# Two of three attention outputs transposed by DMA instead of by TensorE, in a two-layer hybrid encoder

## The diff under test

The Turn items of B and C go to SyncE's list instead of TensorE's, right behind the divisions of their group. SyncE waits for both halves of the division and issues four DMA transposes of 128x128 bf16 from OTM straight into OT. TensorE's four matmuls, the PSUM bank and the copy by VectorE or ScalarE go. The ring's "turned" and the merge's "ot done" now come from two DMA semaphores, one per ring buffer. A's 16 Turns per layer stay as they were.

```diff
--- before.py
+++ after.py
@@ -273,7 +273,11 @@
         for half in v.ends:
             self.put(Norm(v.gid, v.stage, v.l, half, v.acc[half], v.bn[half]))
         if 1 in v.ends:
-            self.pend.append([3 if v.stage == "A" else 2, v])
+
+            if v.stage == "A":
+                self.pend.append([3, v])
+            else:
+                self.put(Turn(v.gid, v.stage, v.l, v.p, v.g, v.m, 0, 0))
 
 
 
@@ -731,7 +735,7 @@
     s_nrm = signal("normed")
     s_turn = signal("turned")
     s_ota = signal("ot_act")
-    s_otv = signal("ot_dve")
+    s_xbar = [signal("turned_dma%d" % i, 16) for i in range(2)]
     s_gate = signal("gate")
     s_branch = signal("branch")
     s_early = signal("early_gate")
@@ -893,7 +897,7 @@
                         i.then_inc(*s_val.up(("acc", it.gid, 0)))
                 keys = [("acc", it.gid, half) for half in it.ends if half == 1 or not cells[1]]
                 i.then_inc(*s_val.up(("values", it.sid), *keys))
-            elif t is Turn:
+            elif t is Turn and it.stage == "A":
                 w.wait_ge("const")
                 w.wait_ge("normed", it.gid, 0)
                 w.wait_ge("normed", it.gid, 1)
@@ -913,7 +917,8 @@
                     if it.h == 3:
                         i.then_inc(*s_early.up(("early", it.l, it.g, it.k, 0)))
                 else:
-                    w.wait_ge("ot done", it.l, it.k)
+                    for ring in range(1 if it.k == 0 else 2):
+                        w.wait_ge("ot done", it.l, it.k, ring)
                     wb = unit_k(it.u, 512, 4, 1024)
                     for kc in (2 * it.h - 8, 2 * it.h - 7):
                         i = mm(e, PS[it.bank][:, :], wb[:, kc, :], OT[it.k][:, kc, sl(it.g)], kc == 0, kc == 3)
@@ -1033,15 +1039,12 @@
                 if it.stage != "A":
                     keys.append(("bank", base + 1, it.bn1))
                 i.then_inc(*s_exp.up(*keys))
-            elif t is Turn and it.stage != "B":
+            elif t is Turn and it.stage == "A":
                 w.wait_ge("turned", it.gid)
                 if it.l > 0:
-                    w.wait_ge("x kept", 1 if it.stage == "A" else 3)
-                if it.stage == "A":
-                    i = e.activation(out=OT[0][:, :, tl(it.m)], in_=PS[it.bank].rearrange("p (c q) -> p c q", c=4), func=AF.Copy)
-                else:
-                    i = e.activation(out=OT[2][:, it.p, sl(it.g)], in_=PS[it.bank][:, :], func=AF.Copy)
-                i.then_inc(*s_ota.up(("bank", it.bank, it.bn), ("ot done", it.l, 0 if it.stage == "A" else 2)))
+                    w.wait_ge("x kept", 1)
+                e.activation(out=OT[0][:, :, tl(it.m)], in_=PS[it.bank].rearrange("p (c q) -> p c q", c=4), func=AF.Copy).then_inc(
+                    *s_ota.up(("bank", it.bank, it.bn), ("ot done", it.l, 0, 0)))
             elif t is Late:
                 ti = (it.tn - 1) % 4
                 w.wait_ge("raw", it.l, it.g, it.k, 0)
@@ -1201,12 +1204,6 @@
                 o = o[:, it.half::2, :] if it.stage == "A" else o[:, 4 * it.half:4 * it.half + 4, :]
                 e.tensor_tensor(out=o, in0=ACV[it.acc][:, :, 0:64], in1=rcp.unsqueeze(2).to_broadcast([128, 4, 64]),
                                 op=ALU.mult).then_inc(*s_nrm.up(("normed", it.gid, it.half), ("bank", it.acc, it.bn)))
-            elif t is Turn and it.stage == "B":
-                w.wait_ge("turned", it.gid)
-                if it.l > 0:
-                    w.wait_ge("x kept", 2)
-                e.tensor_copy(out=OT[1][:, it.p, sl(it.g)], in_=PS[it.bank][:, :]).then_inc(
-                    *s_otv.up(("bank", it.bank, it.bn), ("ot done", it.l, 1)))
             elif t is Early and it.h in (3, 5):
                 part = 0 if it.h == 3 else 1
                 w.wait_ge("early", it.l, it.g, it.k, part)
@@ -1342,6 +1339,16 @@
                 if it.l > 0:
                     w.wait_ge("x kept", it.g)
                 e.dma_start(out=XTf[it.g], in_=(x_d if it.l == 0 else xs_d)[it.g]).then_inc(*s_x[it.g].up(("x", it.l, it.g)))
+            elif t is Turn and it.stage != "A":
+                k = 1 if it.stage == "B" else 2
+                w.wait_ge("normed", it.gid, 0)
+                w.wait_ge("normed", it.gid, 1)
+                if it.l > 0:
+                    w.wait_ge("x kept", k + 1)
+                for c in range(4):
+                    e.dma_start(out=OT[k][:, it.p, tl(4 * it.g + c)], in_=OTM[:, it.gid % 2, c * 128:(c + 1) * 128],
+                                transpose=True).then_inc(
+                        *s_xbar[it.gid % 2].up(("turned", it.gid), ("ot done", it.l, k, it.gid % 2)))
             elif t is StoreX:
                 for c in range(NCH):
                     w.wait_ge("xt", "m", 1, it.g, c)
```

## What the kernel has to compute

```python
def hybrid_mixer(h, w_in, b_forget, sinks, rel_table, w_branch, w_out):
    proj = jnp.einsum('bsd,de->bse', h, w_in)
    ...
    o_a = sliding_window_sink_attention(heads(qa, A_HEADS), heads(ka, A_KV_HEADS),
                                        heads(va, A_KV_HEADS), sinks)
    o_b = forgetting_attention(heads(qb, B_HEADS), heads(kb, B_HEADS), heads(vb, B_HEADS),
                               fb + b_forget)
    o_c = chunked_relpos_attention(heads(qc, C_HEADS), heads(kc, C_HEADS), heads(vc, C_HEADS),
                                   rel_table)
    branches = jnp.stack([o_a, o_b, o_c], axis=2)                          # (b,s,3,W)
    y = jnp.einsum('bskw,kwd->bskd', branches, w_branch)                  # (b,s,3,D)
    g = jax.nn.sigmoid(gates.reshape(b, s, N_BRANCH, D_MODEL))
    merged = jnp.sum(g * y, axis=2)
    return jnp.einsum('bsd,de->bse', merged, w_out)

def reference(x, c, ...):
    cond = jax.nn.silu(c)
    for l in range(DEPTH):
        mod = jnp.einsum('bd,de->be', cond, w_ada[l]) + b_ada[l]
        sh_m, sc_m, g_m, sh_f, sc_f, g_f = jnp.split(mod, 6, axis=-1)
        h = modulate(rms_norm(x, norm_mix_g[l]), sh_m, sc_m)
        x = x + g_m[:, None, :] * hybrid_mixer(h, w_in[l], ...)
        h = modulate(rms_norm(x, norm_ffn_g[l]), sh_f, sc_f)
        x = x + g_f[:, None, :] * swiglu(h, w_ffn_in[l], w_ffn_out[l])
    return rms_norm(x, final_norm_g)
```

## Where the time went without the edit

| | |
|---|---|
| median of 3 runs | 2528.54 us (2525.93 to 2645.97) |
| profiled execution | 2530.69 us, span 2528.9 us on the slowest core |
| cores | 2516.1 to 2528.9 us, mean granted clock 0.991 to 0.995 |
| PE busy | 2451.5 us, 97% of the span |
| PEld (weight loads) | 1297.0 us, 51% |
| VectorE busy | 1046.5 us, 41% |
| ScalarE busy | 927.9 us, 37% |
| GpSimd busy | 294.0 us, 12% |
| chain that ended last | PE 92%, DVE 2%, DMA 2%, issue 1%, ACT 1% |
| DMA queues | software (GpSimd's) 99.76 MB, 26.8% of 16 engines; hardware (SyncE's) 45.61 MB, 5.5% |

### One profiled run, no edit

How to read it: one execution, slowest core, us unless ns; L and a number is a source line. 1 busy time by engine, 2 the same in 40 slices (tenths; PEclk the granted TensorE clock), 3 DMA queues, 4 the chain that set the end, 5 groups by cost and what they waited for, 6 DMA issues and landing times.

```text
span 2528.9 us, 47007 instructions; the slowest of 8 cores (2516.1 to 2528.9 us)
## 1 busy us (share of the span) xinstructions
PE 2451.5 (97%) x17944; PEld 1297.0 (51%) x17944; DVE 1046.5 (41%) x1837; ACT 927.9 (37%) x1256; POOL 294.0 (12%) x351
## 2 busy tenths in 40 slices
PE   4999999999999999999999999999999999999997
PEld 1466766744444444444445666766444444444443
DVE  2664343344446223142366444344444451323326
ACT  3577765532225210101245767555222351011112
POOL 3310010000003100001130100000000110000002
PEclk9999999999999999999999999999999999999999
DMA  9334323112234652534441111121222532222214
GB/s 214 63 46 62 57 44 64 27 25 41 41 48 115 103 78 40 78 59 63 97 119 29 17 23 23 33 58 26 36 40 42 134 51 34 42 34 42 42 26 133
DMA packets 66920, 148.37 MB, mean 59 GB/s; under 512 B 6592, under 2 KB 19456, under 8 KB 64272
## 3 DMA queue, kind: packets, MB, share of 16 engines
q0 software_dynamic: 55664, 99.76, 26.8%
q1 hardware_dynamic: 11040, 45.61, 5.5%
HBM read 228.12 MB, written 16.97 MB: 97 GB/s over the span
## 4 chain that ended last, share of the span: by engine, by line
PE 92%; DVE 2%; DMA 2%; issue 1%; ACT 1%; POOL 0%; DVEq 0%; POOLq 0%; ACTq 0%
PE ps L754 79%; PE ps L753 13%; DMA sb_WS<-wada 1%; DMA sb_WS<-win 1%; ACT sb_HT L997 1%; DVE sb_W L1139 0%; DVE sb_TMPF L1103 0%; DVE sb_XT L1094 0%; DVE sb_RCP L1196 0%; DMA sb_WS<-wfi 0%; ACT sb_TMPF L978 0%; DVE sb_W L1130 0%; DVE sb_W L1143 0%; ACT sb_RS L985 0%; ACT sb_PT L1027 0%
## 5 line engine op out<-in xcount | busy, mean ns | idle before, releaser
L754 PE MATMUL ps<-sb_HT,sb_WS 128*128 128x512 bf16 (+1 forms) x5760 | 1344.5, 382 | 19.0 <-ACT sb_HT L997 5.5
L754 PEld LDWEIGHTS ps<-sb_HT,sb_WS 128*128 128x128 bf16 (+1 forms) x5760 | 552.8, 98 | 673.1 <-issue 59.2
L1027 ACT ACTIVATE sb_PT<-ps 128x1024 bf16<-128x1024 f32 x392 | 401.0, 1024 | 232.8 <-PE ps L753 226.2
L754 PE MATMUL ps<-sb_W,sb_WS 128*128 128x512 bf16 x1920 | 418.3, 379 | 0.6 <-DVE sb_W L1263 0.6
L1061 ACT ACTIVATE sb_TMPF<-ps 128x512 f32<-128x512 f32 x176 | 104.7, 597 | 696.5 <-PE ps L754 696.4
L1263 DVE TENSOR_TENSOR sb_W<-ps,sb_TMPF 128x512 bf16<-128x512 f32 x176 | 121.4, 691 | 484.6 <-PE ps L754 472.3
L754 PEld LDWEIGHTS ps<-sb_W,sb_WS 128*128 128x128 bf16 x1920 | 187.5, 98 | 226.9 <-issue 2.4
L753 PE MATMUL ps<-sb_W 128*128 128x512 bf16 (+3 forms) x1088 | 258.0, 327 | 4.1 <-DVE sb_W L1139 2.2
L1256 DVE SCALAR_TENSOR_TENSOR sb_XT<-ps,sb_modT,sb_XT 128x512 f32<-128x512 f32 x256 | 186.4, 748 | 153.9 <-PE ps L754 153.2
L1055 ACT ACTIVATE sb_TMPF<-ps 128x512 f32<-128x512 f32 x184 | 109.9, 597 | 355.8 <-PE ps L754 348.3
L753 PEld LDWEIGHTS ps<-sb_W,sb_PT 128*128 128x128 bf16 x3792 | 179.5, 97 | 78.4 <-issue 13.4
(11 more groups left out here) (87 smaller groups left out, 1438.7 us busy)
## 6 DMA issues: line engine op xcount, KB each, us to landing
sb_WS<-wada POOLq DMA_DIRECT2D x48, 512.0 KB, 8.7
sb_WS<-wfi POOLq DMA_DIRECT2D x44, 512.0 KB, 6.2
sb_WS<-wmg POOLq DMA_DIRECT2D x48, 384.0 KB, 5.7
sb_WS<-win POOLq DMA_DIRECT2D x54, 256.0 KB, 4.3
sb_WS<-wfo POOLq DMA_DIRECT2D x24, 512.0 KB, 6.0
sb_XT<-x SPq DMA_DIRECT2D x5, 2048.0 KB, 14.5
xs<-sb_XT SPq DMA_DIRECT2D x4, 2048.0 KB, 8.2
sb_XT<-xs SPq DMA_DIRECT2D x4, 2048.0 KB, 16.6
```

The costliest lines, as they stand in the source:

```text
L754: return e.matmul(o, lhsT=l_, rhs=r_, start=st, stop=sp)
L1027: i = e.activation(out=PTF[:, pp * 1024:(pp + 1) * 1024], in_=PSA[:, base * GS:(base + 2) * GS], func=AF.Exp)
```

## Forecast, written ahead of the run

TensorE was taken to set the pace in both layers' mixers, busy 97% of the span. From 2528.5 us, less 14 for matmuls and 3 for idle time, plus 2 for exposed transposes: about 2514 us, range 2503 to 2545.

## Measured

The kernel now needs 2.4% more time.

The kernel became slower: 2588.47 us against 2527.23 us, medians of four runs each. In each four, one run with a die at a lower clock throughout (3029 us and 2646 us) counts in these medians only; such runs are left out of the ratio and of all that follows. The other runs took 2586.4 to 2589.3 us against 2524.9 to 2528.5 us, a ratio of 1.0242 with a 95% interval of 1.0226 to 1.0258. The forecast was 2514 us.

What follows compares the result with a forecast made beforehand.

Steps and rivals of the forecast that it cites:

- the account of what is added: 256 transposing transfers of 32 KB from SyncE's queue, in both layers' mixers; an exposed 1 or 2 us per layer, 2 us in the sum.
- the two-buffer ring: Two output buffers of the divisions: a group is divided in about 9 us, a buffer wanted two groups later, so transposes fit.
- the merge at a layer's end: C's branch matmuls start some 7 us after a layer's last division; an exposed 1 or 2 us per layer is possible.
- What TensorE no longer does: In both layers' mixers, 64 groups of four matmuls go; their time comes off nearly whole, since TensorE sets the pace.
- 14 us for 256 matmuls: 64 groups of four matmuls in both layers, each group holding TensorE for 0.22 us by its starts, come off.
- 3 us of idle time: Idle time before such matmuls, 6.1 us for all 384: two thirds, 4 us at most, may go; the sum took 3.
- 4 to 6 us for a group: Estimated time for SyncE's four transposing transfers of one group, where ordinary loads of that queue land in 2.9 us.
- The two gate units: At a layer's end, two units of 2.9 us each and eight gate matmuls separate the last division from C's branch matmuls.
- The rival named in the prediction: SyncE or the transposing path takes 12 us a group; C's 32 groups come 3 us later each, 2610 us; slower, chance 0.13.

## Review

### Why the prediction was wrong

**The main cause.** The changed kernel took 2588.5 us against 2527.2 because the load of C's bias table had slipped behind the transposes in SyncE's list. SyncE now waits for the last division of a head pair, issues four transposes of 1.23 us each, and only then the 256 KB load, which lands 2.9 us later. VectorE, whose next step reads that table, stood still for 70.3 us in eight places; behind it TensorE ran dry, and after each of the eight stops it worked at its lower clock (granted clock 0.50, 1.2 GHz) for some microseconds. Putting the eight loads ahead of the transposes, with nothing else changed, gave 2510.9 to 2513.8 us, some 76 us less. Making only that late order in the kernel before, whose transposes stay on TensorE, gave 2599.3 and 2602.6 us.

**The step that failed** is the account of what is added: the sum gave back 2 us for the transposes and put the delay of other loads at nothing, and that delay was 76 us. The prediction asked whether the transposes themselves would be late for their own readers: the two-buffer ring, and the merge at a layer's end. It did not ask what else stands behind them in SyncE's list. That list had been nearly empty in the mixer, and its loads ran 40 to 50 us ahead of their use because SyncE had no wait for the present head pair in front of them. A wait for the last division at its head took this lead from every later load, whoever reads it. Both kinds of evidence were at hand before the run: the list's order (the last Turn of a pair is planned ahead of the next bias load), and the bias load's issue 40 us before its use.

**What TensorE no longer does was read rightly, and the net sum came out partly by luck.** The sum took off 14 us for 256 matmuls at 0.055 us each, read from the distance of starts rather than from the 219 ns of a single one, and 3 us of idle time, and gave 2 us back: 2514 us. With the bias load ahead of the transposes the kernel took 2510.9 to 2513.8 us. In the middle of the C pairs it gained 0.22 to 0.24 us a group on the kernel before (core 0); 0.22 was forecast. But both terms were under-sized. With the transposes taken out altogether, the stretch from the first division of B to the last of C was shorter by 10.9 us in layer 0 and 10.2 us in layer 1 on core 0, 21 us where the sum had 17. And the transposes gave back more than 2 us where it counts: with them layer 0's stretch was up to 6.5 us longer, by core. Whether the extra 4 us came from idle time or from the copies of VectorE and ScalarE was not tried.

**The transposes' own time was under-sized, but small beside the 76 us.** The forecast was 4 to 6 us for a group, and that the ring of two buffers allows more. Four issues of 1.23 us and a landing of 2.4 us make about 7.3 us. In layer 0 the ring did not always allow it: with the bias load ahead, VectorE waited for it in three places, 2.9 to 8.8 us in all by core, and between 170 and 230 us the landing on core 7 had a median of 9.3 us. Layer ends did not suffer: on core 0, from the last division of layer 0 to the first merged result it was 9.0 us before and 9.1 us with transposes and the bias load ahead. (The two gate units that the prediction took as 2.9 us each are 2.8 and 2.6 us apart by their starts; the 7 us that it added up from them holds.)

**The rival named in the prediction** (12 us a group, each C group 3 us late, 2610 us) came nearer to the measured time than the forecast did, for another reason. The C groups did not come evenly late: on core 0 the lateness of a division against the same one in the kernel before jumped at the bias step, once in the last B pair and in each of the first three C pairs of a layer, by 6 to 8 us (15 us at the first, whose load landed only after 6.6 us), and shrank in between.

**Issue time.** The issues had the larger part of the damage: with the load between SyncE's wait and the four transposes, still late but not behind the issues, the kernel took 2532.3 to 2545.0 us and VectorE waited 31.8 us in place of 70.3. The Trainium skill, page "DMA: Bandwidth & Descriptors", section "Issuing engines are not separate DMA queues", says that starting DMAs from several engines only saves the sequencer's issue time, "which is usually small relative to the DMA itself". The trace differs here: one issue took 1.23 us of SyncE's queue, half of the 2.4 us in which such a transfer lands, and four in a row took 4.9 us.

**What stays open.** A kernel without any transposes took 2503.1 and 2503.8 us, 7 to 11 us under the one with them and the load ahead. Layer 0's head pairs, where the ring's waits stand, account for up to 6.5 us of it; the rest is open, and two runs are few. Why transposes landed so late in layer 0 was not tried either.

### What to carry to other kernels

When work moves to a queue, look at what stands behind it there, not only at when the moved work itself is needed: a wait at the head of an in-order list takes the lead from every later load. Prefetches that ran a whole stage ahead without being asked should be issued ahead of any item that waits for the present stage. And a load's slack is a row of the trace before: its issue set against its first use. That first use is the step at which an engine's list stops for it, which can come well before the result is needed.

### What the runs showed of the hardware

- A DMA transpose of 128x128 bf16 from SBUF to SBUF held SyncE's queue for 1.23 us (median of 256) and landed after 2.4 us; the longest landing was 11.8 us. With the bias load ahead, the median landing on core 7 was 9.3 us between 170 and 230 us and 2.4 us in layer 1; the cause was not tried.
- It makes many small packets: the hardware queue went from 11,040 packets to 52,000 and from 45.61 to 54.03 MB, which is 160 packets for each 32 KB transfer.
- A plain load of 256 KB issued right behind four transposes took 516 ns of SyncE's queue (510 ns where it stood behind the group before the last). Issued after SyncE had waited, ahead of the transposes, it took 352 ns (342 ns in the kernel before).
- TensorE's granted clock fell from 1.00 to 0.50 in a stop of 6.13 us and was back at 0.93 in the stretch from 446 to 448 us, after some 4 us of work at the lower level.
